# Both attention layers rewritten: unnormalised probabilities, and ScalarE copies the outputs out of PSUM

## The chip, the cores and the metric

One Trainium2 chip, one core in use. The metric is device time in microseconds (us) of the whole program on that core. The kernel before has a median of 3515.49 us over 3 runs (3514.15 to 3516.9).

## What is computed

One step of a hybrid streaming encoder with two layers, on 1024 new frames of one stream ("prompt") and 16 new frames of each of 8 running streams that have 128 cached frames. The model width is 1024, with 16 heads of 64; the feed-forward width is 2816. Layer 0 uses forgetting attention (causal, with a bias from cumulative log forget gates), layer 1 band attention (own chunk of 64 frames and the 8 before it, with a learned bias by distance) over a shared K and V. Cut to the prompt's path and the attentions:

```python
def fox_attention_prompt(q, k, v, logf):              # layer 0
    cum = jnp.transpose(jnp.cumsum(logf, axis=1), (0, 2, 1))
    ...
        s = jnp.einsum('bqhd,bkhd->bhqk', qb, k) * scale
        s = s + cq[..., :, None] - cum[..., None, :]
        s = jnp.where(key_pos[None, :] <= qpos[:, None], s, NEG_INF)
        p = jax.nn.softmax(s, axis=-1)
        return jnp.einsum('bhqk,bkhd->bqhd', p, v)

def band_attention_prompt(q, k, v, rel_bias):         # layer 1
    ...
        s = jnp.einsum('bqhd,bkhd->bhqk', qs, ks) * scale + bias
        s = jnp.where((key_pos >= 0)[None, :], s, NEG_INF)
        p = jax.nn.softmax(s, axis=-1)
        return jnp.einsum('bhqk,bkhd->bqhd', p, vs)
...
        h = h + merge_heads(fox_attention_prompt(q, k, v, lf)) @ w_a_out[l]
...
        h = h + merge_heads(band_attention_prompt(q, kb_p, vb_p, rel_bias[j])) @ w_b_out[j]
        h = h + swiglu(rms_norm(h, g_ffn[l]), w_gate_up[l], w_down[l])
```

The running streams go the same way, each frame of them over the 128 cached frames of its own stream and that stream's new frames. The updated keys, values and gates are outputs too.

## The kernel before

Everything is f32. TensorE gets each f32 operand as two halves in a 32-bit matmul type, a rounded high part and a low remainder; a product is then two or three matmuls. Tokens are nine tiles of 128: eight of the prompt and one, S, with the 16 frames of all eight streams. The program is a sequence of stages, each with its own code on each engine: the projections in and the gates (to 394 us), forgetting attention `fox` (394 to 857), its output projection `aout` (857 to 968), the feed-forward `ffn0` (968 to 1827), the projections `band_in` (1827 to 2166), band attention `band` (2166 to 2543), its output projection `bout` (2543 to 2655) and `ffn1` (to the end).

`attention_block` (L783) makes both attentions. A unit is one query tile of one head: scores of up to 1024 columns (128 for each key block), made into probabilities, turned (transposed) and multiplied with V. A prompt tile i has i + 1 key blocks in `fox` and at most five in `band`. The S unit has nine: the cached keys of every stream and the new ones; what belongs to another stream is masked by an extra matmul of `own` and `others` (L1236). Two heads are one pair with 18 units, and a loop runs over the eight pairs. In a step, unit n is at `score` (L1220, TensorE), and earlier units are at later places:

- one step behind, `maximum` (L1203, VectorE): adds the bias, negates, writes `pr`, and gives the minimum;
- two behind, `exp` (L1150, ScalarE), with the row sum;
- three behind, the scaling by the inverse row sum: by VectorE in `fox` (L1185), by GpSimd in `band` (L1077);
- four behind, `turn` (L1262): transposes of 128 x 128 into one of three PSUM buffers `tp`, in rounds of at most four blocks; ScalarE writes the rounded half (`high`, L1115) and VectorE the remainder (`low`, L1170). A unit with over four blocks has a second round, which is split one step later;
- six behind, `values` (L1239): a group of two prompt tiles, or S alone, accumulates V times turned probabilities in the PSUM area `op`. The weights are [high | low] of V, 64 columns each, so partitions 0 to 63 and 64 to 127 hold two addends;
- seven behind, the output: ScalarE copies partitions 64 to 127 (`half_out`, L1156), VectorE adds the others (L1212) into `att`, and SyncE stores a head's `att` into the scratch `attn_turned` (L995).

TensorE's order in a step is `turn`, `score`, `values`. GpSimd makes the biases of `fox` (L1058, L1060) and the low half of V (`values_low`, L1024, in three slices); ScalarE makes the high half (L1126). V is loaded once for a pair into the one buffer `vraw` (L990), keys, queries and bias rows once for a head (L974).

`dense_block` does the projections. Where its input is the attention's output, `Turned` (L195) loads a tile of `attn_turned` (`fetch`, L216) and splits it into high (L224, ScalarE) and low (L228, VectorE). The weights come in two chunks of 512 columns, split by `chunk_low` and its partner. A tile's matmuls are L251 to L253, three for each of eight weight blocks. In the first chunk VectorE's order is: two empty calls of `scaled`, the first chunk's low parts with `low(0)`, and then, for each tile t, `low(t + 1)` and the emptying of the accumulator.

Of the kernel before, what the change touches and what calls it, by code (L numbers as in the profile page):

```python
# [20 lines left out]
P = 128  # L21
# [173 lines left out]
class Turned:  # L195


    def __init__(self, ph, src, xh, xl):
        self.src, self.xh, self.xl = src, xh, xl
        self.raw = ph.sb("at", [P, 2, KC, P])  # L200
        self.loaded = [ph.sem(f"at_loaded{i}") for i in range(2)]
        self.high_ready, self.low_ready = ph.sem("high_ready"), ph.sem("low_ready")
# [4 lines left out]
    def rsqrt(self, pool, t):  # L207
        pass

    def scaled(self, dve, t):  # L210
        pass

    def turn(self, pe, t):
        pass

    def fetch(self, sp, t):  # L216
        if t >= 2:
            sp.wait_ge(self.low_ready, t - 1)
        sp.dma_start(self.raw[:, t % 2], self.src[:, t * P:(t + 1) * P].rearrange("(c p) n -> p c n", p=P)
                     ).then_inc(self.loaded[t % 2], 16)  # L220

    def high(self, act, t):
        act.wait_ge(self.loaded[t % 2], 16 * (t // 2 + 1))
        act.activation(self.xh[:, :, t * P:(t + 1) * P], self.raw[:, t % 2], ACT.Copy).then_inc(self.high_ready, 1)  # L224

    def low(self, dve, t):
        dve.wait_ge(self.high_ready, t + 1)
        dve.tensor_tensor(self.xl[:, :, t * P:(t + 1) * P], self.raw[:, t % 2],  # L228
# [34 lines left out]
def dense_block(nc, name, h, ident, half, w_of, kinds, gain_of=lambda n: None, turned_src=None,  # L263
                stage_stores=None, turned_stores=None, cached=None, cached_stores=None, x_in=None, load_x=None,
# [38 lines left out]
    with Phase(nc, name) as ph:  # L303
        xh = ph.sb("xh", [P, KC, TOK], F32R)
        xl = ph.sb("xl", [P, KC, TOK], F32R)
        with Phase(nc, name + "w") as pw:
# [5 lines left out]
            if turned_src is not None:  # L312
                src = Turned(pw, turned_src, xh, xl)
# [159 lines left out]
            with nc.Block() as block:  # L473
# [109 lines left out]
                def _(dve):  # L583
# [4 lines left out]
                    def chunk(ck):  # L588
                        first = ck.n == 0
                        for t in range(NT):  # L590
# [5 lines left out]
                            elif first:  # L596

                                if t + 1 < NT:
# [184 lines left out]
def attention_block(nc, name, ident, ks_d, qh_d, ql_d, v_parts, out_d, cq=None, negcum=None, toep=None):  # L783

# [3 lines left out]
    S = QT  # L794

    def width(i):
        return STREAMS + 1 if i == S else (i + 1 if fox else min(i, BAND_TILES) + 1)

    def first_key(i):
        return QT if i == S else i + 1 - width(i)  # L800


    by_turns = list(range(QT))
    order = [(0, S)] + [(0, i) for i in by_turns] + [(1, by_turns[0]), (1, S)] + [(1, i) for i in by_turns[1:]]
    U = len(order)
    groups = []
    for hh in (0, 1):
        groups += [(hh, (S,))] + [(hh, (i, i + 1)) for i in by_turns[0::2]]
    G = len(groups)
    GH = G // 2  # L810
    last_unit = [max(order.index((hh, i)) for i in tiles) for hh, tiles in groups]
# [1009 lines left out]
```

## Time and profile before

| | us | share |
|---|---|---|
| median of 3 runs | 3515.49 | |
| the profiled execution, its span | 3516.8 | |
| TensorE (PE) busy | 3217.5 | 91% |
| TensorE weight loads (PEld) | 2680.0 | 76% |
| VectorE (DVE) busy | 1489.9 | 42% |
| ScalarE (ACT) busy | 1174.2 | 33% |
| GpSimd (POOL) busy | 423.7 | 12% |

The span is that of one execution, recorded by the hardware profiler; it lies 1.3 us above the median. The shares are means over stages with different limits, so a stage is read by its own row. A matmul's time lasts to its modelled end, and matmuls overlap: the distance between two starts is the time that one takes, its length is more.

### The profile page before, as it was taken

What the parts mean: (1) busy time and instruction counts of PE and PEld (TensorE: products, weight loads), DVE (VectorE), ACT (ScalarE), POOL (GpSimd) and SP (SyncE); (2) the same over time, 40 slices, a digit from 0 to 9 for tenths busy, and PEclk for the clock granted to TensorE, in tenths of its full rate; (3) what the DMA queues carried; (4) which work ended last, traced back from release to release, by engine and by line L of the source; (5) the groups of instructions that cost most, each with busy time, mean ns of one, the idle gap of its engine ahead of it and who ended that gap; (6) DMA issues with size and microseconds to landing.
All of it is one profiled execution on the core that took longest, in us unless ns stands there. A gap on an engine that the chain in (4) does not pass through costs nothing. (4 is left out here: it accounts for less than half of the span.)

```text
span 3516.8 us, 47851 instructions
## 1 busy us (share of the span) xinstructions
PE 3217.5 (91%) x16000; PEld 2680.0 (76%) x16000; DVE 1489.9 (42%) x2930; ACT 1174.2 (33%) x2540; POOL 423.7 (12%) x686
## 2 busy tenths in 40 slices
PE   8999577776999999999989997888699999999998
PEld 7877366665878888888878886777677888888887
DVE  3121388887243333333332221776634333333333
ACT  4232266665142211112223323777623122111122
POOL 0000245542000000000000001444300000000000
PEclk9999799998999999999999998999999999999999
DMA  4885343452441111111014884444322111111111
GB/s 153 200 250 166 137 153 141 153 178 74 125 156 60 48 36 36 36 36 52 19 51 144 241 213 160 158 157 160 106 84 78 37 51 56 36 36 36 36 36 54
DMA packets 329715, 363.82 MB, mean 103 GB/s; under 512 B 25200, under 2 KB 270976, under 8 KB 323344
## 3 DMA queue, kind: packets, MB, share of 16 engines
q1 hardware_dynamic: 329616, 362.52, 32.8%
q8 instruction: 60, 0.98, 0.1%
q14 instruction: 39, 0.32, 0.0%
HBM read 255.23 MB, written 120.98 MB: 107 GB/s over the span
## 5 line engine op out<-in xcount | busy, mean ns | idle before, releaser
L251 PE MATMUL ffn_gu<-ffn_gh,ffn_xh 128*128 128x512 f32 x1584 | 635.2, 401 | 0.0
L253 PE MATMUL ffn_gu<-ffn_gh,ffn_xl 128*128 128x512 f32 x1584 | 619.6, 391 | 0.0
L252 PE MATMUL ffn_gu<-ffn_gl,ffn_xh 128*128 128x512 f32 x1584 | 619.3, 391 | 0.0
L1517 DVE TENSOR_TENSOR all_h<-ffn_dn,all_h 128x1024 f32<-128x1024 f32 x198 | 242.4, 1224 | 354.3 <-PE ffn_dn L253 354.3
L1501 DVE TENSOR_TENSOR ffn_hid<-ffn_gu,ffn_gate 128x256 f32<-128x256 f32 x198 | 83.8, 423 | 722.2 <-ACT ffn_gate L1494 722.2
L1494 ACT ACTIVATE ffn_gate<-ffn_gu 128x256 f32<-128x256 f32 x198 | 75.7, 382 | 833.0 <-PE ffn_gu L253 833.0
L253 PEld LDWEIGHTS ffn_gu<-ffn_gh,ffn_xl 128*128 128x128 f32 x1584 | 298.0, 188 | 63.1
L252 PEld LDWEIGHTS ffn_gu<-ffn_gl,ffn_xh 128*128 128x128 f32 x1584 | 298.9, 189 | 56.8
L251 PEld LDWEIGHTS ffn_gu<-ffn_gh,ffn_xh 128*128 128x128 f32 x1584 | 298.4, 188 | 56.0
L251 PE MATMUL ffn_dn<-ffn_dh,ffn_hidh 128*128 128x512 f32 x792 | 308.4, 389 | 2.9 <-DVE ffn_hidl L1512 2.9
L253 PE MATMUL ffn_dn<-ffn_dh,ffn_hidl 128*128 128x512 f32 x792 | 309.0, 390 | 0.0
L252 PE MATMUL ffn_dn<-ffn_dl,ffn_hidh 128*128 128x512 f32 x792 | 308.2, 389 | 0.0
L1508 ACT ACTIVATE ffn_hidh<-ffn_tps 128x256 fp32r<-128x256 f32 x198 | 75.6, 382 | 438.1 <-PE ffn_tps L1472 438.1
L251 PEld LDWEIGHTS ffn_dn<-ffn_dh,ffn_hidh 128*128 128x128 f32 x792 | 148.7, 188 | 34.1 <-DVE ffn_hidl L1512 3.3
L251 PE MATMUL qkvw_acc<-qkvw_h,qkv_xh 128*128 128x512 f32 x432 | 173.5, 402 | 0.0
L251 PE MATMUL band_inw_acc<-band_inw_h,band_in_xh 128*128 128x512 f32 x432 | 172.7, 400 | 0.0
L253 PEld LDWEIGHTS ffn_dn<-ffn_dh,ffn_hidl 128*128 128x128 f32 x792 | 148.6, 188 | 30.9
L252 PEld LDWEIGHTS ffn_dn<-ffn_dl,ffn_hidh 128*128 128x128 f32 x792 | 148.7, 188 | 30.8
L1269 PE MATMUL fox_tp<-all_ident,fox_pr 128*128 128x128 f32 x720 | 125.4, 299 | 49.5 <-DVE fox_ptl L1174 29.3
L253 PE MATMUL qkvw_acc<-qkvw_h,qkv_xl 128*128 128x512 f32 x432 | 169.9, 393 | 0.0
L252 PE MATMUL qkvw_acc<-qkvw_l,qkv_xh 128*128 128x512 f32 x432 | 169.3, 392 | 0.0
L253 PE MATMUL band_inw_acc<-band_inw_h,band_in_xl 128*128 128x512 f32 x432 | 169.2, 392 | 0.0
(231 smaller groups left out, 6066.2 us busy)
## 6 DMA issues: line engine op xcount, KB each, us to landing
ffn_graw<-in_w_gate_up SPq DMA_DIRECT2D x40, 1024.0 KB, 7.5
ffn_draw<-in_w_down SPq DMA_DIRECT2D x22, 1024.0 KB, 4.9
fox_ks<-k_split SPq DMA_DIRECT2D x16, 1088.0 KB, 5.6
fox_ncb<-negcum SPq DMA_DIRECT2D x16, 1088.0 KB, 10.1
band_ks<-k_split SPq DMA_DIRECT2D x16, 1088.0 KB, 5.5
qkvw_raw<-in_w_a_in SPq DMA_DIRECT2D x5, 2048.0 KB, 9.6
out<-qkvw_stage SPq DMA_DIRECT2D x36, 256.0 KB, 3.2
q_high<-qkvw_th SPq DMA_DIRECT2D x72, 128.0 KB, 2.5
```

What stands on the lines that cost most here:

```text
L251: pe.matmul(out, xh, wh, start=first, stop=False)
L252: pe.matmul(out, xh, wl, start=False, stop=False)
L253: return pe.matmul(out, xl, wh, start=False, stop=last)
L1269: last = pe.transpose(tp[:, (base + k) % TB, b * P:(b + 1) * P], pr[slot_of[n]][:, (j + b) * P:(j + b + 1) * P], ident[:])
L1494: act.activation(gate[:], gu[:, t % 2, 0:GW], ACT.Silu).then_inc(gate_ready, 1)
L1501: dve.tensor_tensor(hid[:], gu[:, t % 2, GW:2 * GW], gate[:], ALU.mult).then_inc(hid_ready, 1)
L1508: act.activation(hidh[:].rearrange("p c n -> p (c n)"), tps[:, 0:GW], ACT.Copy).then_inc(hidh_ready, 1)
L1517: dve.tensor_tensor(h[:, t, :], dn[:].rearrange("p a n -> p (a n)"), h[:, t, :], ALU.add).then_inc(dn_used, 1)
```

## The change

The rewrite concerns `attention_block`, `Turned`, and VectorE's order in `dense_block`.

- The loop over pairs becomes one list of 144 steps over 16 heads of nine units, S first in each head. `turn` comes three steps behind `score`, `values` of a group five and its output six behind the group's last unit.
- Probabilities stay unnormalised. Row sums are kept in `sums` for all tiles and heads. `Turned` makes the inverse (VectorE), spreads it over 64 columns a head (GpSimd), transposes it (TensorE, eight blocks a tile) and multiplies the loaded tile (VectorE).
- The S unit has two key blocks. `begin` makes eight matmuls of 32 moving columns (keys as weights), ScalarE copies one half, VectorE adds the other, and the sum is transposed into the scores beside the two matmuls of the new keys. Its `values` are two matmuls of 128 columns and 16 of 16.
- `op` has a PSUM bank of its own. ScalarE copies all 128 partitions of a group's output to `att` in one instruction. There is no add in the attention: a head is stored as two halves, which `Turned` loads and GpSimd adds.
- V is split (copy and subtraction over 17 blocks at once) by GpSimd alone, for the next head, behind the bias of tile 5.
- In `fox` a head's loads are 13 instead of four, as the cached bias rows of each stream come separately.

```diff
 class Turned:
     def rsqrt(self, pool, t):
...
+        pool.tensor_copy(self.rows[:, t % 2], self.inv[:, t, :].rearrange("p (u o) -> p u o", o=1)
+                         .to_broadcast([P, HEADS, HD])).then_inc(self.rows_ready, 1)
+        pool.wait_ge(self.loaded[s], 32 * (t // 3 + 1))
+        pool.tensor_tensor(out=self.raw[:, s, 0], in0=self.raw[:, s, 0], in1=self.raw[:, s, 1],
+                           op=ALU.add).then_inc(self.added, 1)
     def scaled(self, dve, t):
+        if t == 0:
+            dve.reciprocal(self.inv[:], self.sums[:]).then_inc(self.inv_ready, 1)
+        dve.wait_ge(self.added, t + 1)
+        for half in range(2):
+            part = self.raw[:, t % 3, 0, 4 * half:4 * half + 4, :]
+            dve.wait_ge(self.spread, 2 * t + half + 1)
+            dve.tensor_tensor(part, self.ptr[:, half, :].rearrange("p (c n) -> p c n", c=4), part,
+                              ALU.mult).then_inc(self.scaled_done, 1)
     def turn(self, pe, t):
+        pe.wait_ge(self.rows_ready, t + 1)
+        for half in range(2):
+            if t:
+                pe.wait_ge(self.scaled_done, 2 * (t - 1) + half + 1)
+            for j in range(4):
...
+                last = pe.transpose(self.ptr[:, half, j * P:(j + 1) * P], pair, self.ident[:])
+            last.then_inc(self.spread, 1)
     def high(self, act, t):
-        act.wait_ge(self.loaded[t % 2], 16 * (t // 2 + 1))
+        act.wait_ge(self.scaled_done, 2 * t + 2)
...
 def dense_block(nc, name, h, ident, half, w_of, kinds, gain_of=lambda n: None, turned_src=None,
...
                             elif first:
+                                if t + 2 < NT:
+                                    src.scaled(dve, t + 2)
                                 if t + 1 < NT:
                                     src.low(dve, t + 1)
...
+def attention_block(nc, name, ident, ks_d, qh_d, ql_d, v_parts, out_d, sums, cq=None, negcum=None, toep=None):
+    LT, LV, LO = 3, 5, 6
+    TB, PB, PTB = 3, 4, 2
+    BB = 3
...
+                def store_head(hd):
+                    sp.wait_ge(o_done, GH * (hd + 1))
+                    for u in range(2):
+                        sp.dma_start(out_d[u, hd * HD:(hd + 1) * HD, :], att[hd % 2][u * HD:(u + 1) * HD, :]
+                                     ).then_inc(att_stored[hd % 2], 16)
+                load_head(0)
+                load_values(0)
+                load_head(1)
+                for hd in range(HEADS):
+                    if hd % 2 and hd + 1 < HEADS:
+                        load_values((hd + 1) // 2)
+                    if hd + 2 < HEADS:
+                        load_head(hd + 2)
+                    store_head(hd)
...
+            def _(pool):
+                def split_values(hd):
+                    b, at = hd % 2, hd % 2 * HD
+                    if b == 0:
+                        pool.wait_ge(v_loaded, 16 * len(v_parts) * (hd // 2 + 1))
+                    if hd >= 2:
+                        pool.wait_ge(pv_done, GH * (hd - 1))
+                    pool.tensor_copy(vs[b][:, :, 0:HD], vraw[:, :, at:at + HD]).then_inc(vh_done, 1)
+                    pool.wait_ge(vh_done, hd + 1)
+                    pool.tensor_tensor(out=vs[b][:, :, HD:P], in0=vraw[:, :, at:at + HD],
+                                       in1=f32(vs[b][:, :, 0:HD]), op=ALU.subtract).then_inc(vl_done, 1)
...
+                if fox:
+                    fox_streams(0)
+                    for n in range(N):
+                        hd, i = head_of(n), tile_of(n)
+                        if i == S:
+                            diagonal(hd)
+                            if hd == 0:
+                                split_values(0)
+                        else:
+                            unit_bias(n)
+                        if i == 5 and hd + 1 < HEADS:
+                            split_values(hd + 1)
+                        if i == 6 and hd + 1 < HEADS:
+                            fox_streams(hd + 1)
+                else:
+                    for hd in range(HEADS):
+                        band_streams(hd)
+                        band_edges(hd)
+                        split_values(hd)
+            @block.scalar
...
+                def out(g):
+                    hd, tiles = g // GH, tiles_of(g)
+                    w = P * len(tiles)
+                    act.wait_ge(pv_done, g + 1)
+                    if g % GH == 0 and hd >= 2:
+                        act.wait_ge(att_stored[hd % 2], 32 * (hd // 2))
+                    act.activation(att[hd % 2][:, tiles[0] * P:tiles[0] * P + w], op[:, 0:w], ACT.Copy).then_inc(o_done, 1)
...
+                for s in STEPS:
+                    n = turned_at(s)
+                    if n is not None:
+                        high(n, True)
+                    if 0 <= s - 1 < N:
+                        exp(s - 1)
+                    if group_at(s, LO) is not None:
+                        out(group_at(s, LO))
+                    if n is not None:
+                        high(n, False)
+                    if begun_at(s) is not None:
+                        begun(begun_at(s))
+            @block.vector
...
+                for s in STEPS:
+                    if 0 <= s - 1 < N:
+                        maximum(s - 1)
+                    n = turned_at(s)
+                    if n is not None:
+                        low(n, True)
+                    if n is not None:
+                        low(n, False)
+                    if begun_at(s) is not None:
+                        begun(begun_at(s))
+            @block.tensor
...
+                def values(g):
+                    hd, tiles = g // GH, tiles_of(g)
+                    v = vs[hd % 2]
+                    pe.wait_ge(vl_done, hd + 1)
+                    if g:
+                        pe.wait_ge(o_done, g)
+                    pe.wait_ge(tl_done, rounds_through(last_unit(g)))
...
+                for s in STEPS:
+                    if turned_at(s) is not None:
+                        turn(turned_at(s))
+                    if begun_at(s) is not None:
+                        begin(begun_at(s))
+                    if group_at(s, LV) is not None:
+                        values(group_at(s, LV))
+                    if 0 <= s < N:
+                        score(s)
```

## Rows read from the trace of the kernel before

**Rows 1.** Stages: window, its length, busy PE, PEld, DVE, ACT, POOL, clock, DMA, GB/s

```profile
394.00:857.00 463.00, 347.42 (x2176) 300.16 (x2176) 382.26 (x896) 279.99 (x659) 228.13 (x357) 0.89 0.42 148
560.00:587.00 27.00, 21.09 (x141) 18.20 (x139) 24.91 (x57) 17.07 (x40) 13.85 (x22) 0.94 0.53 181
857.00:968.00 111.00, 100.84 (x432) 82.93 (x432) 32.94 (x43) 19.60 (x27) 0.00 (x0) 0.93 0.46 139
2166.00:2543.00 377.00, 293.32 (x2016) 259.88 (x2016) 250.54 (x752) 270.29 (x691) 158.40 (x229) 0.94 0.45 151
```

**Rows 2.** Instruction groups: the scaling in `fox`; busy us, mean ns | idle before

```profile
L1185 DVE TENSOR_SCALAR fox_pr<-fox_pr,fox_inv 128x384 f32<-128x384 f32 (+3 forms) x144 | 116.7, 811 | 5.1
```

**Rows 3.** Timeline of PE, `fox`, two groups: start, length us, [idle before <- releaser]

```profile
585.70 0.32 PE L1258 MATMUL fox_sp_wide<-fox_sth,fox_vs 128*128 128x128 f32 x1 [1.21 <-DVE fox_att L1212]
...
587.76 0.51 PE L1269 MATMUL fox_tp<-all_ident,fox_pr 128*128 128x128 f32 x3
...
610.64 0.33 PE L1258 MATMUL fox_sp_wide<-fox_pth,fox_vs 128*128 128x256 f32 x1
...
612.53 0.41 PE L1269 MATMUL fox_tp<-all_ident,fox_pr 128*128 128x128 f32 x2
```

**Rows 4.** Timeline of DVE, `fox`: maxima, and a 128-column low

```profile
415.67 0.42 DVE L1203 CUSTOM_DVE_ANT_0 fox_pr<-fox_sp_wide,fox_bias 128x256 f32<-128x256 f32 x1
...
582.19 0.27 DVE L1174 TENSOR_TENSOR fox_stl<-fox_tp,fox_sth 128x128 fp32r<-128x128 f32 x1
582.38 0.67 DVE L1203 CUSTOM_DVE_ANT_0 fox_pr<-fox_sp_wide,fox_bias 128x512 f32<-128x512 f32 x1
...
593.81 1.21 DVE L1203 CUSTOM_DVE_ANT_0 fox_pr<-fox_sp_wide,fox_bias 128x1024 f32<-128x1024 f32 x1
```

**Rows 5.** Timeline of ACT, `fox`: a high, two exps, an output copy

```profile
581.11 0.28 ACT L1115 ACTIVATE fox_pth<-fox_tp 128x128 fp32r<-128x128 f32 x1 [0.49 <-PE fox_tp L1269]
...
583.10 0.72 ACT L1150 ACTIVATE fox_pr<-fox_pr,fox_mneg 128x512 f32<-128x512 f32 x1 [1.71 <-DVE fox_mneg L1203]
...
583.94 0.38 ACT L1156 ACTIVATE fox_half_out<-fox_sp_wide 64x256 f32<-64x256 f32 x1
...
595.06 1.15 ACT L1150 ACTIVATE fox_pr<-fox_pr,fox_mneg 128x1024 f32<-128x1024 f32 x1 [0.57 <-DVE fox_mneg L1203]
```

**Rows 6.** Timeline of PE, `fox`: the scores of a stream unit

```profile
567.44 0.50 PE L1233 MATMUL fox_sp_wide<-fox_ks,fox_qh 128*128 128x512 f32 x1 [2.45 <-DVE fox_att L1212]
...
568.01 0.43 PE L1236 MATMUL fox_sp_wide<-fox_others,fox_own 128*128 128x512 f32 x1
568.24 0.63 PE L1233 MATMUL fox_sp_wide<-fox_ks,fox_qh 128*128 128x512 f32 x1
568.66 0.63 PE L1234 MATMUL fox_sp_wide<-fox_ks,fox_ql 128*128 128x512 f32 x1
```

**Rows 7.** Timeline of PE, gates: nine small matmuls

```profile
378.63 0.73 PE L763 MATMUL gate_pf<-all_ident,gate_z 16*128 16x16 f32 x9 [1.50 <-DVE gate_z L721]
```

**Rows 8.** Timeline of the SyncE queue, `fox`: a store, a last V load

```profile
447.68 0.55 SPq L997 DMA_DIRECT2D attn_turned<-fox_att  x1
...
450.04 1.37 SPq L993 DMA_DIRECT2D fox_vraw<-out  x1
```

**Rows 9.** DMA issues in 394:857: count, KB each, median us to landing

```profile
fox_vraw<-out SPq DMA_DIRECT2D x8, 64.0 KB, 5.5
```

**Rows 10.** Timeline of POOL, `fox`: a two-input and a one-input operation

```profile
574.92 1.00 POOL L1024 TENSOR_TENSOR fox_vs<-fox_vraw,fox_vs 128x384 fp32r<-128x384 f32 x1
...
587.59 1.01 POOL L1058 TENSOR_SCALAR fox_bias<-fox_ncb,fox_cqh 128x896 f32<-128x896 f32 x1 [0.84 <-DVE fox_mneg L1203]
```

**Rows 11.** Timeline of ACT, `aout`: the second tile's high

```profile
868.72 1.06 ACT L224 ACTIVATE aout_xh<-aoutw_at 128x1024 fp32r<-128x1024 f32 x1 [0.51 <-DMA aoutw_at<-attn_turned]
```

**Rows 12.** Timeline of PE: eight transposes of a projection; the first matmul of `aout`

```profile
23.55 1.04 PE L170 MATMUL qkvw_ptr<-all_ident,qkvw_xn 128*128 128x128 f32 x8
...
866.39 0.80 PE L251 MATMUL aoutw_acc<-aoutw_h,aout_xh 128*128 128x512 f32 x1 [14.52 <-DVE aout_xl L228]
```

More of the change, by code:

```diff
@@ L796, in width @@
     def width(i):
-        return STREAMS + 1 if i == S else (i + 1 if fox else min(i, BAND_TILES) + 1)
+        return 2 if i == S else (i + 1 if fox else min(i, BAND_TILES) + 1)
     def first_key(i):
[L800 to L808, printed above, removed]
@@ L928, in pairs_loop @@
-        def pairs_loop(eng, steps):
-            steps(0, range(U), True)
-            with eng.Fori(1, PAIRS) as p:
-                steps(p, range(U), False)
-            steps(PAIRS - 1, range(U, out_step[-1] + 1), False)
-        def groups_at(p, first, step, steps_of):
-            for g, s in enumerate(steps_of):
-                if s == step:
-                    yield g, p
-                elif s == step + U and not first:
-                    yield g, p - 1
+        bias_done, diag_made, bsm_part, bsm_made = (ph.sem(x) for x in ("bias_done", "diag_made", "bsm_part", "bsm_made"))
@@ L1108, in _ @@
             @block.scalar
             def _(act):
-                def high(p, first, step, part):
-                    for n, pp in stage_units(p, first, step, part):
-                        for r, cnt, g, hi, _ in splits(n, part):
-                            act.wait_ge(t_done, pp * R + r + 1)
-                            wait(act, pv_done, pp * G + through_before(g))
-                            act.activation(hi, tp[:, r % TB, 0:cnt * P].rearrange("p (k q) -> p k q", q=P),
-                                           ACT.Copy).then_inc(th_done, 1)
@@ L1239, in values, with begin @@
-                def values(p, g, scored):
-                    hh, tiles = groups[g]
-                    if g % GH == 0:
-                        pe.wait_ge(vl_done, (2 * p + hh + 1) * NV)
-                    wait(pe, o_done, p * G + g)
-                    if scored is not None:
-                        pe.wait_ge(max_done, scored)
-                    pe.wait_ge(tl_done, p * R + rounds_through(last_unit[g]))
+                def begin(hd):
+                    b, r = hd % 2, begun_round[hd]
+                    pe.wait_ge(kq_loaded[b], 48 * (hd // 2 + 1))
+                    if r >= TB:
+                        pe.wait_ge(tl_done, r - TB + 1)
+                    for x in range(STREAMS):
+                        at = S * P + x * NEW
+                        last = pe.matmul(tp[:, r % TB, 2 * NEW * x:2 * NEW * (x + 1)],
+                                         ks[b][:, (QT + x) * P:(QT + x + 1) * P], q2[b][:, :, at:at + NEW],
+                                         start=True, stop=True)
+                    last.then_inc(t_done, 1)
```

635 lines of the change are left out of this document (286 added, 349 removed).

## The prediction

> **What bounds the kernel now.** I first cut the span into its stages [rows 1]: forgetting attention 463 us, its output projection 111, band attention 377, and a second projection like the first. The other 2450 us or so (projections in, FFNs) are dense TensorE work which the diff does not touch. The reader should see which engine is full in each stage. In the forgetting attention it is VectorE: 24.9 of 27.0 us in a steady stretch, with TensorE at 21.1 and ScalarE at 17.1. The largest part of that load is the scaling of every probability tile by its row sum, 116.7 us in 144 instructions [rows 2]. In band attention, where GpSimd does that scaling, no engine is full: TensorE 293 of 377, ScalarE 270, VectorE 251. There the time lies in waits between engines. The projections are TensorE throughout (100.8 of 111) behind a start in which it waits.
>
> **What is removed.** The scaling, the reciprocal and the add of each output's two halves leave the attention; the stream unit shrinks from nine key blocks to two. By the prices below, the operations left in one forgetting head (nine units) take VectorE some 13 us against 24 now (382 / 16), ScalarE 13.6, TensorE 16.5, GpSimd 14.6 to 16. If one of these lists set the time, a head would take 17 us instead of some 27. It does not: the new order ties the engines into one ring, and I take the time of a head from that ring.
>
> **The ring, part A: values wait for ScalarE's copy.** In every step TensorE now runs the transposes, then `values`, and `score` last. `values` of a group waits for `o_done` of the group before it. ScalarE makes that copy (`out`) behind `exp(s - 1)` in its queue, and this exp needs the score which TensorE issued last in the previous step. So score, maximum, exp, copy and the next `values` follow each other, and the step's score stands behind the wait. The kernel before issues the score ahead of `values` and still shows 1.21 us of such a wait [rows 3].
>
> Prices: a 512-column maximum releases exp 0.72 us after its start, a 128-column tile more costs 0.135 [rows 4]. From exp to the copy behind it 0.84 us at 512 columns and 0.107 per tile more; the copy of 256 columns 0.38 [rows 5] and 0.05 to TensorE; 128 partitions instead of 64 I take at the same price, since columns set it in the rows. A group over eight key blocks takes 1.89 us, the stream group of 18 small matmuls 2.06 [rows 3]; scores go at the same rate per column, plus 0.2 until a result is seen. From the 256-column unit on: max 0.45, exp 0.63, copy 0.43, group of tiles 6 and 7 1.89, score 0.70, max 0.72, exp 0.84, copy 0.43, stream group 2.06, score 0.83, max 0.85, exp 0.95, copy 0.32, group of tiles 0 and 1 0.35, score 1.08: 12.5 us.
>
> **The ring, part B: two rounds of transposes.** Units of five tiles and more are turned in two rounds. In each step the chain is maximum, exp, (copy), ScalarE's second `high`, VectorE's second `low`, and only then VectorE's next maximum, since both queues are in order. A 128-column high is 0.28, a 128-column low 0.20 when the next operation follows [rows 4, 5]. Four such steps: 1.12 + 1.16 + 0.40 + 0.80 (with the stream scores' `begun`); 1.26 + 1.15 + 0.39 + 0.34; 0.45 + 0.63 + 0.40 + 0.96; 0.31 + 0.40 + 1.20: 11.0 us. A whole forgetting head is 23.5.
>
> For band the two groups (1.35 instead of 1.89) and narrower scores leave 11.7 in part A, and 8.5 in part B: 20.2. The waits lower TensorE's clock now and then: after a wait of 2.45 us the 512-column matmuls of a stream unit stand 0.42 us apart instead of 0.23 [rows 6]. I add 0.5 per head: 24.0 and 20.7.
>
> The 16-column matmuls of the stream unit have no row with 128 x 128 weights. Bounds: 0.114 us each as the 128-column ones now [rows 3], and 0.064 by nine of 16 columns with 16 rows of weights [rows 7]. I take 0.114, because the weights have the same shape; the low end would take 0.8 us off each head, 26 in all. The Trainium skill ("TensorE: Matmul & The Clock Gate", LDWEIGHTS) says that a weight load costs by its columns alone, 107 ns for 128, and no less for fewer rows. The 0.064 of [rows 7] contradicts the second half; by the page the low end falls away and the sum stays.
>
> **GpSimd and V.** The high half of V moves from ScalarE to GpSimd, and the whole split of head h + 1 stands in GpSimd's queue between the biases of tiles 5 and 6 of head h. When h is odd that split needs a fresh pair of heads. SP issues this load behind `store_head(h - 1)`, which waits for the copy that also releases head h's stream group. From there: 0.1 + 0.6 for the second store, 2.36 us from store to last V issue [rows 8], 5.5 to land [rows 9], a copy of 1088 columns, a subtraction, the bias of tile 6. A two-input 384-column operation takes 1.00 us, a one-input one of 896 takes 1.01 [rows 10]: copy 1.2 (at most 2.7, were it priced as two-input; I take the one-input row, as it reads one tile), subtraction 2.6 with its wait 0.2, bias 1.4. That is 14.0 to 15.5 us, where the ring alone reaches tile 6's maximum after 6.4. Behind the waiting GpSimd stand the biases of tiles 6 and 7, for which VectorE, then ScalarE and TensorE wait. I take 7.8 us on seven odd heads (1 to 13): 55 us, 52 to 63. Band has its biases ready and does not need V until the next head, so there it costs nothing. The extra SP issues (13 loads a head instead of 4, two stores) take some 6 us of 24 and are needed a head later: nothing; without that slack they would cost up to 6 us a head. Unrolling the pairs leaves no row to price; nothing, either way.
>
> **Sum of the attentions.** Forgetting: lead to the first 256-column maximum 24 (now 21.7 [rows 4]; the first V split comes ahead of the first bias), 15 heads at 24.0, less 4.1 as head 0 has no group before it, 55 for V, tail 29.2 (part A 12.5, part B without a next head 9.5, last group 1.9, its copy 0.6, stores and the stage's end 4.7, an estimate): 464, against 463. Band in the same way: 15 + 15 x 20.7 - 3.5 + 25.5 = 348, against 377: 29 less.
>
> **The projections.** `Turned` now loads both halves, adds them on GpSimd, turns the spread inverse sums on TensorE and multiplies on VectorE. VectorE must finish `scaled(1)` before it splits any weight, and this needs the second tile's two loads. Now the second tile is there 11.7 us into the stage [rows 11], after 3.1 MB (two tiles and the first weight chunk, by their shapes); 1 MB more at this rate is 15.1. Then GpSimd's add over 1024 columns 2.4 (2.7 at the most, [rows 10]), two products 1.25, two weight parts 1.3, `low` 1.25 (VectorE's 1024 columns took 1.21 [rows 4]): the first matmul at 21.5 instead of 9.4 [rows 12], 12.1 late.
>
> In the first chunk `low(t)` stands behind `scaled(t + 1)` in VectorE's queue, and that waits for transposes which TensorE issues only after tile t - 1. So before each of tiles 1 to 7 TensorE turns eight blocks (the first four seen after 0.7 of 1.04 [rows 12]), then waits for two products and a low: 0.7 + 1.22 + 1.22 + 0.1 = 3.25, seven times 22.8. Stops of 2 us lower the clock as in [rows 6]; between nothing and 1.7 us a tile, I take 0.7: 5. Together 40 per projection, 80 for both.
>
> Sum: 3516.8 + 1 - 29 + 80 = 3569 for the span. The median of the runs is 1.3 below the span, so 3568.
>
> **Rivals.** (1) Faster: the ring is looser than I made it. A head takes a time halfway between the ring and TensorE's own list (20.3 of 24.0 and 16.5, 17.8 of 20.7 and 14.7), because the small matmuls go at 0.064 and the two-round steps overlap. For it: VectorE, which fills the stage now, loses almost half of its load. Against it: the 1.21 us wait in an order that hides more. It gives 15 x 3.7 and 15 x 2.9 less, 3469; it ends below today's time from 1.8 us a head on. (2) V is there in time, the projections are as worked out: 55 less, 3513, no change. For it: the loads of a pair land in about 5 us. Against it: one V buffer, and the store ahead in SP's queue. (3) The clock. In [rows 6] one wait of 2.45 us cost the stream scores 0.8 us, and the new kernel stops 14 times for 2 us in the projections and three times a head. If TensorE's share of each ring and of each first chunk runs half at the lower level, that is 1.2 more a head and 7 per projection: 50 more, 3618. The Trainium skill ("TensorE: Matmul & The Clock Gate", HAM oscillation) says that a kernel which pauses between bursts pays the slow start after each pause. The mean clock of 0.89 in today's stage [rows 1] bears it out in part.
>
> **How the numbers follow.** Forecast 0.55; (1) 0.25; (2) 0.08; (3) 0.12. A run tells 0.2% (7 us) from no change. Faster takes (1) and a little of (2): 0.27; same 0.07; slower 0.66. The forecast's own range, from the ends above, is 3525 to 3605. To hold 8 in 10 it reaches to most of (1) and to (3): 3470 to 3620.
>
> **What would show it.** Right: TensorE's longest waits in both attentions are for ScalarE's copy, about 2 us ahead of the stream group; VectorE waits for GpSimd's bias once in two heads, 7 to 9 us, in the forgetting stage alone; the projections take about 150 us with some 2.3 us of wait for `low` before tiles 1 to 7, and start 21 us into the stage. Wrong: a period under 22 us for a forgetting head or 19 for a band head, GpSimd never waiting for V, or projections under 125 us.

## The result and the profile after

The changed kernel is slower: a median of 3602.49 us over 4 runs (3598.63 to 3605.37) against 3514.82 for the kernel before beside it, ratio 1.0249, 95% interval 1.0234 to 1.0263. The forecast was 3568, the range 3470 to 3620. The profiled execution has a span of 3603.7 us, 86.9 more than that of before.

Cut by stage, from the profiled executions. A projection lasts from its first load of the attention's output to its last matmul, band attention from the last matmul of the projection ahead of it. `fox` is counted from 394 us in every kernel; the last matmuls ahead of it start between 390 and 395. "The rest" is all other stages, which the diff does not touch.

| kernel | median | fox | aout | band | bout | the rest, less that of before |
|---|---|---|---|---|---|---|
| before | 3514.8 | 462.9 | 109.9 | 382.0 | 109.9 | 0 |
| changed | 3602.5 | 463.5 | 159.6 | 365.9 | 156.5 | 6.1 |

Forgetting attention takes what it took, band attention gains 16 us, and the two projections lose 96 together. Windows of the changed kernel, with the columns of [rows 1]:

```profile
394.00:857.00 463.00, 333.12 (x2096) 298.04 (x2096) 207.95 (x512) 227.37 (x593) 211.27 (x324) 0.84 0.44 143
857.00:1017.00 160.00, 123.68 (x503) 100.21 (x504) 47.66 (x61) 19.66 (x27) 31.82 (x18) 0.83 0.44 126
2215.00:2580.00 365.00, 293.98 (x1936) 262.48 (x1936) 187.24 (x512) 207.38 (x594) 75.29 (x99) 0.87 0.52 171
2580.00:2741.00 161.00, 119.70 (x504) 96.93 (x504) 49.38 (x63) 20.93 (x28) 32.30 (x20) 0.86 0.31 87
```

VectorE's load in `fox` fell from 382 us to 208 as the change meant it to, and no engine is full any more (TensorE is busiest, 333 of 463): the stage is made of waits. The granted clock fell in every stage that [rows 1] shows: `fox` 0.89 to 0.84, `band` 0.94 to 0.87, `aout` 0.93 to 0.83.

The wait for the copy is where the prediction put it. TensorE around the stream group of an odd head (timeline: start, length, instruction, idle time before it and its releaser):

```profile
608.83 0.36 PE L1271 MATMUL fox_op<-fox_pth,fox_vs 128*128 128x256 f32 x1 [1.52 <-ACT fox_att L1127]
...
611.27 0.38 PE L1241 MATMUL fox_tp<-all_ident,fox_pr 128*128 128x128 f32 x2
613.39 0.30 PE L1254 MATMUL fox_op<-fox_sth,fox_vs 128*128 128x128 f32 x1 [1.74 <-issue]
...
613.71 0.26 PE L1257 MATMUL fox_op<-fox_stl,fox_vs 128*128 128x16 f32 x1
613.83 0.26 PE L1257 MATMUL fox_op<-fox_sth,fox_vs 128*128 128x16 f32 x1
...
614.65 0.36 PE L1257 MATMUL fox_op<-fox_sth,fox_vs 128*128 128x16 f32 x1
614.86 0.36 PE L1257 MATMUL fox_op<-fox_stl,fox_vs 128*128 128x16 f32 x1
...
616.36 0.78 PE L1230 MATMUL fox_score<-fox_ks,fox_q 128*128 128x512 f32 x1
```

ScalarE in the same stretch:

```profile
612.20 0.72 ACT L1133 ACTIVATE fox_pr<-fox_pr,fox_mneg 128x512 f32<-128x512 f32 x1
...
612.92 0.36 ACT L1127 ACTIVATE fox_att<-fox_op 128x256 f32<-128x256 f32 x1
```

The copy at 612.92 starts as the exp ends, ends at 613.28, and the stream group starts at 613.39. The profile gives that wait to "issue", which means that it saw nothing which the engine waited for; the copy's end 0.1 us ahead of it, as for the wait at 608.83, names it. The 16-column matmuls stand 0.12 us apart, then from 614.4 on 0.21: the clock has gone to its lower level after two waits of 1.5 and 1.7 us (granted clock 1.00 from 608 to 614.3, 0.50 from 614.43 to 618), and the scores at 616.36 run at it too.

TensorE's waits for the copy, ahead of the stream groups (L1254) and of the others (L1271), and its largest wait in `fox` (who waited for whom, us in total, times, longest):

```profile
PE fox_op L1254 <- issue: 26.0, 15, 1.7
PE band_op L1254 <- issue: 26.0, 15, 1.7
PE fox_op L1271 <- ACT fox_att L1127: 21.3, 16, 1.5
PE fox_tp L1241 <- DVE fox_ptl L1158: 55.2, 39, 7.1
```

The last is not for the copy. Seven of its 39 waits, 4.3 to 7.1 us each, are in odd heads and belong to the stop that is shown next.

GpSimd's wait for V, and VectorE's behind it, in the same head:

```profile
609.71 0.37 POOL L1043 TENSOR_SCALAR fox_bias<-fox_diag,all_cq 128x128 f32<-128x128 f32 x1
622.13 1.09 POOL L1010 CAST fox_vs<-fox_vraw 128x1088 fp32r<-128x1088 f32 x1 [12.05 <-DMA fox_vraw<-out]
623.30 2.50 POOL L1012 TENSOR_TENSOR fox_vs<-fox_vraw,fox_vs 128x1088 fp32r<-128x1088 f32 x1
```

```profile
627.16 1.09 DVE L1184 CUSTOM_DVE_ANT_0 fox_pr<-fox_score,fox_bias 128x896 f32<-128x896 f32 x1 [5.13 <-POOL fox_bias L1043]
```

All such waits of VectorE in the stage, and TensorE's waits in the first projection:

```profile
DVE fox_pr L1184 <- POOL fox_bias L1043: 54.1, 9, 8.1
```

```profile
PE aoutw_acc L282 <- DVE aout_xl L259: 28.4, 8, 12.8
PE aoutw_ptr L243 <- POOL aoutw_rows L219: 13.1, 2, 7.9
```

Seven of VectorE's nine waits are those of the odd heads, 4.9 to 8.1 us each; 7.7 us are the start of the first head. The first matmul of `aout` comes 24.1 us into the stage, before it was 9.5 [rows 12]. The other 15.6 us of waiting for `low` are seven stops of 2.2 us, one ahead of each of tiles 1 to 7.

The time of a head is the distance between the maxima of two stream units on VectorE. In `fox`, counted from head 0, the odd heads 1 to 13 take 30.0 to 31.2 us (mean 30.4) and the even ones 23.5 to 26.8 (mean 25.0, without head 0 24.7); in `band` they take 19.5 to 22.4 (mean 21.1).

### The profile page after: what moved, and what is told of

Read it like the earlier page. It is cut to its first block and busy times, and to the rows that moved or that the text cites. A ratio compares the mean times of both kernels' runs of the same rounds, so it can differ in the third digit from the quotient of the medians.

```text
span 3603.7 us, 43068 instructions
## 1 busy us (share of the span) xinstructions
PE 3251.2 (90%) x15984; PEld 2713.7 (75%) x15984; DVE 1285.2 (36%) x2344; ACT 1059.1 (29%) x2376; POOL 386.9 (11%) x559
## 5 line engine op out<-in xcount | busy, mean ns | idle before, releaser
L283 PE MATMUL band_inw_acc<-band_inw_l,band_in_xh 128*128 128x512 f32 x432 | 168.7, 390 | 0.0
```

What stands on the lines that cost most here:

```text
L283: pe.matmul(out, xh, wl, start=False, stop=False)
```

## The experiments

Each kernel but `best`, its kin and `filled` is the changed kernel with one edit. A gain is against the changed kernel's 3602.5. The kernel before, run beside them, had medians of 3516.7 to 3518.4, and 3514.8 beside the changed kernel, so a gain of under some 4 us says nothing.

**score_first**: TensorE issues a step's score ahead of `values`.

```diff
                 for s in STEPS:
...
+                    if 0 <= s < N:
+                        score(s)
                     if group_at(s, LV) is not None:
                         values(group_at(s, LV))
-                    if 0 <= s < N:
-                        score(s)
```

> The changed kernel, with TensorE's order in a step of both attentions made turn, begin, score, values. Theory (ring A: the step's score stands behind values, which waits for ScalarE's copy): a head of forgetting attention without a wait for V goes from 25.0 us to about 20.5, one with it from 30.4 to about 28, a band head from 21.0 to about 18.5; 80 to 95 us less in all, about 3515. Rival (ring B, the rounds of transposes, or TensorE's own work sets the head, and the waits only move): at most the waits seen for the copy go, 3.3 us of a forgetting head, most of it to another wait; 10 to 30 us less, about 3580.

Measured: 3530.01 us, 72 less (ratio to the kernel before 1.0034, 1.0023 to 1.0046). `fox` 434.0, `band` 325.4. That is 8 short of the 80 expected at least. A pair of `fox` heads, with and without the wait for V:

```profile
540.16:569.91 29.75, 19.03 (x125) 16.71 (x126) 12.69 (x33) 13.50 (x37) 13.09 (x20) 0.83 0.65 219
569.91:591.29 21.38, 18.65 (x139) 16.52 (x137) 12.68 (x33) 14.15 (x38) 13.14 (x20) 1.00 0.27 81
```

The ring through score and copy is real: a head without the wait for V takes 21.4 at full clock, where the changed kernel's took 24.7 on average and `v_early`, below, takes 22.9 at full clock. So 1.5 us of the 3.3 are the ring's own, and the rest came with the clock. An odd head hardly moved (29.8): from the end of the copy ahead of its stream group (549.46) to tile 6's maximum (563.63) it is 14.2 us, as in the changed kernel (13.9), since V's chain starts from that copy and not from the scores.

**v_early**: the next pair's V is loaded ahead of the store.

```diff
                 for hd in range(HEADS):
-                    if hd % 2 and hd + 1 < HEADS:
-                        load_values((hd + 1) // 2)
                     if hd + 2 < HEADS:
                         load_head(hd + 2)
+                    if hd % 2 == 0 and hd + 2 < HEADS:
+                        load_values((hd + 2) // 2)
                     store_head(hd)
```

> The changed kernel, with the load of the next pair's V put ahead of the store of the even head before it in SyncE's queue, so that it starts when GpSimd has split the old V, some 20 us before it is wanted. Theory (GpSimd's split waits for V on seven odd heads): odd heads come down from 30.4 us to the even ones' 25, seven times 5.4 = 38 us less, about 3564; VectorE's waits for the bias fall from 54 us to under 15; band attention unchanged. Rival (the ring takes the time back, or the loads collide with those of keys): under 10 us less.

Measured: 3553.34 us, 49 less (ratio 1.01, 1.0083 to 1.0117). `fox` 411.5, 52 less; `band` 367.2. VectorE's waits for the bias fell from 54.1 us to 7.7, which are the first head's. Odd and even heads behind head 0 are alike now, 22.9 to 25.3 us. Two heads, the second with the clock at its upper level throughout:

```profile
507.75:531.44 23.69, 19.13 (x131) 17.22 (x131) 12.96 (x34) 14.04 (x38) 13.18 (x20) 0.93 0.39 129
555.13:578.06 22.93, 17.75 (x131) 15.77 (x131) 12.86 (x33) 14.03 (x38) 13.19 (x20) 1.00 0.46 157
```

More came than the 38 us expected: the odd heads came down by 6.5 us on average and not by 5.4, and the even ones behind the first gained 0.9 as well (24.7 to 23.8). The clock of the heads behind the first rose with it, from 0.85 to 0.93.

**proj_order**: two moves in VectorE's order in the output projections.

```diff
                     src.scaled(dve, 0)
-                    src.scaled(dve, 1)
+                    if storing:
+                        src.scaled(dve, 1)
                     chunk_low(dve, 0, lambda: src.low(dve, 0))
+                    if not storing:
+                        src.scaled(dve, 1)
...
-                                if t + 2 < NT:
-                                    src.scaled(dve, t + 2)
                                 if t + 1 < NT:
                                     src.low(dve, t + 1)
+                                if t + 2 < NT:
+                                    src.scaled(dve, t + 2)
```

> The changed kernel, with two moves in VectorE's order in the two output projections: scaled(1) behind the split of the first weight chunk, and in the first chunk low(t + 1) ahead of scaled(t + 2). Theory (VectorE's order makes the cost): the first matmul comes some 9 us earlier in each, and the waits of 2.2 us for low ahead of tiles 1 to 7 (15.6 in each) go, with some 8 us of lower clock: 25 to 33 us less in each, 50 to 66 in all, 3537 to 3552. Rival (loads and transposes make it): the start moves by under 3 us as it waits for the weights anyway, and the wait for low becomes one for the product, since the transposes come only after the tile before; under 15 us less in all, over 3588.

Measured: 3526.38 us, 76 less (ratio 1.0023, 1.0012 to 1.0033). `aout` 121.9, `bout` 122.4, first matmul after 12.1 and 12.4. That is more than the 66 expected at most. TensorE's waits in `aout`, and the stretch ahead of the first matmul, the first chunk's larger part and the remainder:

```profile
PE aoutw_ptr L243 <- POOL aoutw_rows L219: 13.1, 2, 7.9
PE aoutw_acc L282 <- DVE aout_xl L259: 2.6, 2, 1.9
```

```profile
856.00:868.00 12.00, 3.94 (x16) 3.14 (x16) 4.58 (x6) 3.35 (x6) 4.36 (x3) 0.50 0.96 301
868.00:917.00 49.00, 46.95 (x215) 38.73 (x216) 28.32 (x34) 9.41 (x11) 29.56 (x15) 0.92 0.75 206
917.00:977.50 60.50, 60.50 (x272) 50.18 (x271) 15.32 (x22) 6.94 (x11) 0.00 (x0) 1.00 0.37 108
```

The changed kernel behind its first matmul:

```profile
881.60:950.00 68.40, 54.89 (x205) 43.56 (x206) 22.32 (x30) 6.34 (x6) 20.36 (x11) 0.81 0.44 123
950.00:1016.50 66.50, 64.36 (x282) 53.09 (x281) 16.36 (x23) 6.94 (x11) 0.00 (x0) 0.97 0.34 98
```

Of 37.7 us gained in `aout`, 12.0 are the start and 15.6 less 2.6 the stops. The other 12.7 are left to the clock, 0.92 and 1.00 in place of 0.81 and 0.97; no run took it by itself. What is left over the kernel before, 12.0, is 2.6 at the start and 9.4 behind it, where the transposes of the row sums now stand among the matmuls.

The start gained 12.0 and not the 9 expected. VectorE's first two weight parts and GpSimd's add beside them in the changed kernel, then the same two parts here, with GpSimd idle:

```profile
876.18 4.26 DVE L276 TENSOR_TENSOR aoutw_l<-aoutw_raw,aoutw_h 128x512 fp32r<-128x512 f32 x2
876.10 2.34 POOL L222 TENSOR_TENSOR aoutw_at<-aoutw_at 128x1024 f32<-128x1024 f32 x1 [0.18 <-DMA aoutw_at<-attn_turned]
```

```profile
865.68 1.28 DVE L276 TENSOR_TENSOR aoutw_l<-aoutw_raw,aoutw_h 128x512 fp32r<-128x512 f32 x2
```

So the old order also put two of VectorE's operations beside GpSimd's, where they took 3 us more. Why they are slower there, no run here shows.

**dve_out**: VectorE instead of ScalarE copies the outputs, behind the maximum of the same step.

```diff
             @block.scalar
...
-                    act.activation(att[hd % 2][:, tiles[0] * P:tiles[0] * P + w], op[:, 0:w], ACT.Copy).then_inc(o_done, 1)
...
             @block.vector
...
+                    dve.tensor_copy(att[hd % 2][:, tiles[0] * P:tiles[0] * P + w], op[:, 0:w]).then_inc(o_done, 1)
...
                         maximum(s - 1)
+                    if group_at(s, LO) is not None:
+                        out(group_at(s, LO))
```

> The changed kernel, with VectorE instead of ScalarE copying each group's output out of PSUM, behind the maximum of the same step. Theory (values waits for a copy that stands behind exp): the wait ahead of values is shorter by an exp, 0.5 to 0.8 us in two groups or three of a head, while a 256-column copy (0.4) now delays VectorE's low: 10 to 30 us less in both attentions together, 3572 to 3592. Rival (the copy's engine does not matter, since the score behind values is what counts and VectorE's lows become later by as much): within 7 us of the changed kernel.

Measured: 3542.91 us, 59 less (ratio 1.0067, 1.005 to 1.0084); `fox` 439.1, `band` 334.4. Twice the most that was expected, and by its own figures the expectation was summed too low: 0.5 to 0.8 us in two or three groups of 32 heads is 32 to 77, before what the copy delays on VectorE. A band head at full clock:

```profile
2264.31:2282.27 17.96, 15.96 (x122) 14.38 (x121) 12.60 (x38) 11.70 (x33) 2.23 (x6) 1.00 0.75 246
```

**act_first**: ScalarE copies, but ahead of the step's exp. This tells the engine from its queue.

```diff
+                    if group_at(s, LO) is not None:
+                        out(group_at(s, LO))
                     if 0 <= s - 1 < N:
                         exp(s - 1)
-                    if group_at(s, LO) is not None:
-                        out(group_at(s, LO))
```

> The changed kernel, with ScalarE still copying the outputs, but ahead of the exp of the same step instead of behind it. Theory (not the engine but the place in its queue costs: the copy stands behind an exp that waits for a later score): the copy is as early as VectorE's was, and the 59 us that the copy on VectorE brought come back, or most of them, 3540 to 3560. Rival (ScalarE is the wrong engine since its queue, with highs and exps, is on the ring anyway, VectorE's has room): 25 us less or under, 3577 and above.

Measured: 3521.34 us, 81 less (ratio 1.0015, 1.0005 to 1.0024); `fox` 418.5, `band` 323.6. That is more than VectorE's copy brought. A band head at full clock (20.5 in `filled`, below, which has the copy behind the exp), and within another the copy ahead of the exp and the stream group behind it:

```profile
2257.78:2275.48 17.70, 15.97 (x122) 14.35 (x121) 11.48 (x33) 12.44 (x38) 6.78 (x7) 1.00 0.54 186
```

```profile
2282.27 0.38 ACT L1127 ACTIVATE band_att<-band_op 128x256 f32<-128x256 f32 x1
2282.54 0.72 ACT L1133 ACTIVATE band_pr<-band_pr,band_mneg 128x512 f32<-128x512 f32 x1
```

```profile
2282.75 0.30 PE L1254 MATMUL band_op<-band_sth,band_vs 128*128 128x128 f32 x1 [0.80 <-issue]
```

The wait ahead of the stream group is 0.80 us, where the changed kernel has 1.73. So in this order it is not ScalarE that costs, but its copy's place behind an exp which waits for a later score.

**filled**: TensorE works through the two waits, without ending them.

```diff
+                def fill(n, count):
+                    b = head_of(n) % 2
+                    pe.wait_ge(max_done, n - 1)
+                    for x in range(count):
+                        pe.matmul(score_ps[:, n % 2, 0:P], ks[b][:, 0:P], ks[b][:, P:2 * P], start=True, stop=True)
...
                     if group_at(s, LV) is not None:
+                        if 0 <= s < N and group_at(s, LV) and group_at(s, LV) % GH in (0, GH - 1):
+                            fill(s, 12)
                         values(group_at(s, LV))
```

> The changed kernel with 12 extra matmuls of 128 columns (some 1.4 us, into the score buffer which is written next anyway) ahead of the two groups in each head for which TensorE waits 1.5 to 1.7 us for ScalarE's copy. Nothing else moves and the copy is no earlier. Theory (what a wait costs beyond itself is the lower clock after it): TensorE works through the wait, its granted clock in these heads rises from 0.83 to 0.92 towards 1.00, a forgetting head is some 1.5 us shorter and a band head 1.5, together 25 to 60 us less, 3542 to 3577. Rival (the clock falls for another reason, or the matmuls delay what is behind them): within 10 us of the changed kernel or slower.

Measured: 3597.49 us, 5 less (ratio 1.0231, 1.0214 to 1.0248), and the runs of the two kernels overlap (3595.5 to 3602.2 here, 3598.6 to 3605.4 there). What the filling does is read from the heads. The last 14 band heads in the changed kernel, in this one, and one head of it:

```profile
2252.18:2549.24 297.06, 252.51 (x1695) 226.20 (x1694) 163.79 (x450) 179.68 (x519) 65.10 (x84) 0.90 0.55 180
```

```profile
2248.75:2537.74 288.99, 266.25 (x2031) 243.38 (x2030) 163.24 (x450) 179.67 (x519) 65.01 (x84) 0.99 0.56 186
...
2291.43:2311.96 20.53, 18.81 (x146) 17.19 (x145) 11.64 (x33) 12.84 (x38) 3.39 (x6) 1.00 0.67 216
```

The clock rose from 0.90 to 0.99 and 14 heads became 8.1 us shorter, 0.6 each; in `fox`, where the stops for V stay, 0.85 became 0.88 and the gain is 2 us. The theory had the clock right and its price too high; by the time alone the rival's range came true. At full clock a band head is 20.5, so the ring itself, not the clock, holds most of the time.

**best**: score_first, v_early and proj_order together.

> The changed kernel with three of the single edits together: score ahead of values, V loaded ahead of the store, VectorE's order in the projections. If the three causes are separate, the gains add: 72 and 76 from two of them, and now 8.5 us on seven odd heads from the third (29.9 against 21.4 us with score first), 60: 3602 - 72 - 76 - 60 = 3394, 3.4% under the kernel before. Rival (they share slack, as with the copy's wait and the wait for V): 3602 - 76 - 72 - 20 or so, 3435.

Measured: 3418.12 us (ratio 0.972, 0.9704 to 0.9736), between the theory's 3394 and the rival's 3435. Odd `fox` heads take 22.7 to 23.6, even ones 21.3 to 22.0 behind head 0. V is still late: six of the seven odd heads have a wait of 1.7 to 2.4 us for the bias. VectorE's largest wait in `fox` is now for ScalarE's high:

```profile
DVE fox_ptl L1161 <- ACT fox_pth L1114: 135.7, 120, 4.2
PE band_op L1257 <- issue: 12.8, 15, 0.9
```

The second line is TensorE's wait for the copy, ahead of the stream groups of `band`.

**best_dve**: best with dve_out.

> The kernel best, with VectorE instead of ScalarE copying the outputs. Theory (the copy's engine mattered because values waited for it; with score ahead of values there is other work to cover it): within 15 us of best. Rival (VectorE is the better engine in any order, as its copy does not stand behind an exp): 30 us or more under best.

Measured: 3362.22 us (ratio 0.9552, 0.953 to 0.9574), 56 less than best: the theory falls. With score first, `values` stands ahead of the next step's transposes. A late copy then delays these, and behind them ScalarE's high, for which VectorE waited 135.7 us in best and now waits 47.4. TensorE's wait ahead of the stream groups of `band` is gone, and `band`, 39 us shorter, has most of the gain:

```profile
DVE fox_ptl L1151 <- ACT fox_pth L1114: 47.4, 92, 1.0
```

**best_act**: best with act_first.

> The kernel best (score ahead of values, V early, the projections' order), with ScalarE copying the outputs ahead of the exp of the step. With score ahead of values the copy must now wait for a group which TensorE starts behind that score, and the exp behind the copy waits with it. Theory (place in the queue): the copy no longer waits for an exp, but the exp for values, 1.4 to 2 us in each of five groups, partly covered; between best and best_dve, 3370 to 3410. Rival (an exp held up by the copy is as bad as a copy held up by the exp): best's time or more, 3418 and above.

Measured: 3376.66 us (ratio 0.9599, 0.9581 to 0.9617), as the theory had it. ScalarE's copy ahead of the exp is 41 us better than behind it, and 14 worse than VectorE's.

**best_v2**: best_dve, with V also ahead of the next keys in SyncE's queue.

```diff
                 for hd in range(HEADS):
+                    if hd % 2 == 0 and hd + 2 < HEADS:
+                        load_values((hd + 2) // 2)
                     if hd + 2 < HEADS:
                         load_head(hd + 2)
-                    if hd % 2 == 0 and hd + 2 < HEADS:
-                        load_values((hd + 2) // 2)
                     store_head(hd)
```

> The kernel best_dve, with the load of the next pair's V also ahead of the load of keys for the head after next, which waits for the last score of the running head. In best_dve odd heads of forgetting attention still take 23 us against 19.3 for even ones. Theory (what is left there is V landing late): they come down to about 19.5, seven times 3.6 = 25 us less, 3337; band attention unchanged. Rival (the keys, now behind V in the queue, are late instead, or the odd heads are longer for another reason): within 8 us of best_dve.

Measured: 3326.39 us (ratio 0.9462, 0.9446 to 0.9478), 36 less, the quickest of all. Every `fox` head from the second on takes 18.7 us, every band head 16.1 (the first 16.4):

```profile
545.54:564.23 18.69, 17.37 (x131) 15.69 (x131) 14.12 (x38) 12.76 (x33) 13.25 (x20) 1.00 0.55 190
2172.68:2188.78 16.10, 15.52 (x124) 14.38 (x122) 12.85 (x39) 11.38 (x33) 4.65 (x6) 1.00 0.69 236
```

TensorE is busy for 93% and 96% of a head, at full clock: here it is the bound.

**best_v2_act**: best_v2, with ScalarE's copy ahead of the exp.

> The kernel best_v2, with ScalarE instead of VectorE copying the outputs, ahead of the exp of the step as in act_first. Theory (what is left between the engines when nothing else is late is the exp held up by the copy): a forgetting head takes 19.2 us instead of 18.7, as the quickest heads of best_act did, a band head 16.67 instead of 16.10; 15 x 0.5 + 15 x 0.57 = 16 us over best_v2, 3342. Rival (the engine makes no difference in itself): within 6 us of best_v2.

Measured: 3363.1 us (ratio 0.9554, 0.9538 to 0.957), 37 more than best_v2. In this order, where nothing else is late, the engine does matter, and more than expected. Two `fox` heads:

```profile
622.82:643.44 20.62, 19.07 (x131) 17.25 (x131) 12.76 (x33) 13.99 (x38) 13.14 (x20) 0.92 0.72 228
643.44:662.61 19.17, 17.65 (x131) 15.83 (x131) 12.60 (x34) 13.95 (x38) 13.15 (x20) 1.00 0.54 184
```

At full clock the head is the 19.2 us expected; the other 1.45 us is the lower clock, which 13 of the 14 heads after the first show and best_v2's do not. Half a microsecond more of ring brought three times as much of lower clock with it.

The stages of all kernels, defined as in the first table:

| kernel | median | fox | aout | band | bout |
|---|---|---|---|---|---|
| changed | 3602.5 | 463.5 | 159.6 | 365.9 | 156.5 |
| score_first | 3530.0 | 434.0 | 158.1 | 325.4 | 157.4 |
| v_early | 3553.3 | 411.5 | 157.6 | 367.2 | 157.3 |
| proj_order | 3526.4 | 462.1 | 121.9 | 365.4 | 122.4 |
| dve_out | 3542.9 | 439.1 | 159.1 | 334.4 | 158.3 |
| act_first | 3521.3 | 418.5 | 157.6 | 323.6 | 156.3 |
| filled | 3597.5 | 461.0 | 159.7 | 358.1 | 159.9 |
| best | 3418.1 | 386.1 | 121.1 | 329.6 | 122.3 |
| best_act | 3376.7 | 379.2 | 120.4 | 301.1 | 121.2 |
| best_dve | 3362.2 | 368.6 | 124.1 | 290.5 | 120.9 |
| best_v2 | 3326.4 | 330.8 | 121.0 | 286.0 | 122.2 |
| best_v2_act | 3363.1 | 363.3 | 121.9 | 300.8 | 124.1 |

## Why the prediction was right

It was right in sign, and in mechanism at each of its three places; the sum came out 34 us short, out of terms that were off in both directions.

- **The ring.** Forecast 23.5 us for a `fox` head and 20.2 for a band head, before the clock. Measured at full clock: 22.9 in two heads and 24.3 in one (v_early), and 20.5 (filled). Moving the score out of the ring (score_first) or the copy out from behind the exp (act_first) brought 72 and 81 us, so the ring was the bound and not an engine's list. Rival (1), a looser ring, did not come in this order; it is what the same operations do in another: best_v2 takes 18.7 and 16.1, less even than that rival's 20.3 and 17.8.
- **GpSimd and V.** Forecast 14.0 to 15.5 us from the stream group's copy to tile 6's maximum; measured 13.9 (copy ends at 613.28, maximum at 627.16). The size was off in the other path: "the ring alone reaches tile 6's maximum after 6.4", where an even head takes 9.0 (copy ends at 644.05, maximum at 653.04). So an odd head lost 5.7 us (30.4 for 24.7), not 7.8, 40 in all instead of 55. The early load gave back 52, 46 in the odd heads and 6 to 7 in the even ones; that the part beyond 40 is the clock, which rose from 0.85 to 0.93, is argued and not shown. Rival (2) is out.
- **The clock** was the term sized too low. It had 0.5 us a head and 5 for a projection. An even `fox` head behind the first takes 24.7 us against 22.9 at full clock, 1.8; a band head lost 0.6 to it; in a projection 12.7 us are left for it. Rival (3) asked for 1.2 more a head and 7 more a projection than the forecast: about that came in `fox` (1.3 more) and, as a remainder, in the projections (7.7), not in `band` (0.1). So the measured 3602 lies nearer to that rival's 3618 than to the forecast's 3568. Two waits in a `fox` head were followed by 0.21 us a small matmul in place of 0.12, and filling the waits of `band` raised its clock. The Trainium skill ("TensorE: Matmul & The Clock Gate", HAM oscillation) tells of a kernel that stops for its loads between bursts of matmuls and pays the slow start again after each stop; the trace agrees, here after waits for a copy.
- **The projections.** Forecast 40 each, measured 50 and 47: the start 14.6 later (12.1, which had 1.3 us for the two weight parts that took 4.26), seven stops of 2.2 (the term had 2.54 for them beside the transposes' 0.7), the clock above. Two slips in the sum for the start change little: its five terms add up to 21.3 and not 21.5, and 1 MB more at the rate named gives 15.5 and not 15.1.
- **Forgetting and band as sums.** `fox` 464 was forecast and 463.5 came, by errors that cancel, which is luck: V cost 15 less, the heads behind the first took 24.7 instead of 24.0 (0.6 less of ring, 1.3 more of clock), 10 more, and the start and the end of the stage 5 more. Band gained 16 instead of 29: 6 of the missing 13 us are in the heads (21.1 for 20.7), the other 7 at the stage's two ends, and were not followed further.
- **The signs that it named.** The copy's wait came at 1.7 us (about 2), and is TensorE's largest in `band`; in `fox` the largest is the wait for VectorE's low, 55.2 us, behind the late V. VectorE waits for the bias in seven odd heads, 4.9 to 8.1 us (7 to 9), and not in `band`. The projections take 160 and 157 us (about 150) and start at 24 (21).
- **The 16-column matmuls** cost 0.11 to 0.12 us each at full clock, as the 0.114 taken and not the 0.064 of [rows 7].
- **Left open**: 6 us lie in stages that the diff does not touch, about half of them behind each projection. Every kernel run here shows 3 to 6 us there; no run was made for it.

What the change itself names, the copy by ScalarE, costs 59 us of the 87 in the order that it has (dve_out). Undone alone it would still leave the kernel 0.7% slower than before.

## What to carry to other kernels

An operation that frees a buffer for the next matmul group should not stand in its queue behind one that waits for later work of the matmul engine: here the same ScalarE copy cost 81 us more behind an exp than ahead of it. When a rewrite takes load off the full engine, list for each step what every queue waits for, and add up the ring; with nearly half of VectorE's load gone, forgetting attention took as long as before, until the orders of the queues and the copy's place were changed, which made it 29% shorter. A stop on TensorE can cost more than its length, since what follows may run at the lower clock: half a microsecond of ring brought 1.45 us with it in best_v2_act.

## What the runs showed of the hardware

The clock costs a head in steps: heads of the same kernel with the same work differ by 1.45 to 1.6 us with their granted clock (19.17 at 1.00 against 20.62 at 0.92 in best_v2_act; 20.83 at 0.92 against 22.42 at 0.85 in band heads of the changed kernel), which is about as long as the waits of 1.5 and 1.7 us after which it fell. Matmuls whose result nobody reads, issued into the wait, kept it at 0.99 instead of 0.90, and the heads with them were 0.6 us shorter.

Two subtractions of 128x512 on VectorE took 4.26 us beside an add and a copy on GpSimd, and 1.28 with GpSimd idle (`proj_order`, above); what slows them is not shown.
